# A hybrid decoder step: one sample-state product per head over 64 token rows in two slots, instead of two products over 32 rows in one slot

## The edit

`vblk` becomes twice as wide: 8 blocks of 128 columns instead of 4, one for each sequence, over all 64 rows. The mask `own_seq`, and the VectorE instruction that builds `vblk`, grow with it from 64x512 to 64x1024 elements. TensorE does, for each head, still two matmuls of 512 columns, but each over all 64 rows. The one for sequences 0 to 3 stays in its slot, and no longer waits for the prompt's states (`s_st`); the one for sequences 4 to 7 moves to the next slot, behind that slot's level, and keeps that wait, as it writes the bank that the prompt's states are read from.

```diff
-        own_seq = sb("own_seq", [SMP, NB // 2])
+        own_seq = sb("own_seq", [SMP, NB])
...
-("vblk", [SMP, NB // 2, P]))
+("vblk", [SMP, NB, P]))
...
             def g_sample(r, h):
-                if h:
-                    return
                 pe.wait_ge(s_vb, r + 1)
                 pe.wait_ge(s_ktc, 2 * r + 2)
-                pe.wait_ge(s_st, r + 1)
-                for half in range(2):
-
-                    rows = slice(half * SMP // 2, (half + 1) * SMP // 2)
-                    pe.matmul(A[3 - half][:, :], khT[rows, TT, :], vblk[rows, :, :].rearrange("p b v -> p (b v)"),
-                              start=True, stop=True).then_inc(s_dss, 1)
+                if h:
+                    pe.wait_ge(s_st, r + 1)
+                pe.matmul(A[3 - h][:, :], khT[0:SMP, TT, :], vblk[:, 4 * h:4 * h + 4, :].rearrange("p b v -> p (b v)"),
+                          start=True, stop=True).then_inc(s_dss, 1)
...
-                done(dve.tensor_tensor(vblk[:], RV[r // 2 % 2][0:SMP, TT, e:e + P].unsqueeze(1).to_broadcast([SMP, NB // 2, P]),
-                                       own_seq[:].unsqueeze(2).to_broadcast([SMP, NB // 2, P]), ALU.mult), s_vb)
+                done(dve.tensor_tensor(vblk[:], RV[r // 2 % 2][0:SMP, TT, e:e + P].unsqueeze(1).to_broadcast([SMP, NB, P]),
+                                       own_seq[:].unsqueeze(2).to_broadcast([SMP, NB, P]), ALU.mult), s_vb)
...
-    own = (np.arange(SMP)[:, None] // NT % (NB // 2) == np.arange(NB // 2)[None]).astype(np.float32)
+    own = (np.arange(SMP)[:, None] // NT == np.arange(NB)[None]).astype(np.float32)
```

More of the change, by code:

```diff
@@ L407, in program @@
             ("kt0", [P, TOK + SMP]), ("kt1", [P, TOK + SMP]), ("att", [P, TOK]), ("kh", [P, TOK]), ("eb", [P, TOK]),
-            ("qh", [P, TOK]), ("khT", [P, TT + 1, P]), ("S", [P, TT, P]), ("S0", [P, NB, P]), ("S1", [P, NB, P]), ("vblk", [SMP, NB // 2, P]))
+            ("qh", [P, TOK]), ("khT", [P, TT + 1, P]), ("S", [P, TT, P]), ("S0", [P, NB, P]), ("S1", [P, NB, P]), ("vblk", [SMP, NB, P]))
         B, KR, QS, RV, D, QTL, KTL = [b0, b1], [kr0, kr1], [qs0, qs1], [rv0, rv1], [D0, D1, D2], [qt0, qt1], [kt0, kt1]
```

## What the kernel has to compute

```python
S, o = lax.scan(step, s0, (prep(q), prep(k), prep(v), prep(logf)))
# of which the state of each sequence, after its 8 tokens:
    b_last = b[:, -1]
    S = jnp.exp(b_last)[..., None] * S + jnp.einsum(
        'bshk,bshv->bhkv', kc * jnp.exp(b_last[:, None] - b), vc)
```

## Baseline

| | |
|---|---|
| time, median of 3 runs | 1276.8 us (1275.51 to 1278.29) |
| the profiled execution | 1276.8 us, its span 1275.0 us |
| TensorE (PE) busy | 1182.6 us, 93% of the span |
| VectorE (DVE) busy | 728.5 us, 57% |
| ScalarE (ACT) busy | 535.4 us, 42% |
| GpSimd (POOL) busy | 182.7 us, 14% |
| last chain of work: PE / DVE / ACT | 50% / 11% / 2% of the span |
| HGRN2 heads run at about | 355 to 515 us and 545 to 700 us of the span |

### Its profile

The page is one execution under the profiler, slowest core; times in us unless marked ns, Lnnn a source line. Parts: engine busy times, 40 slices in busy tenths (PEclk is TensorE's granted clock), DMA queues, the critical chain, the costliest instruction groups (busy, mean ns, idle before and its releaser), DMA issues.

```text
span 1275.0 us, 22074 instructions
## 1 busy us (share of the span) xinstructions
PE 1182.6 (93%) x8733; PEld 1115.2 (87%) x8733; DVE 728.5 (57%) x1549; ACT 535.4 (42%) x993; POOL 182.7 (14%) x144
## 2 busy tenths in 40 slices
PE   5799999988998998988989999979999999999996
PEld 4699977877888887988978999869999999999996
DVE  5733466646476677387576555464644636546464
ACT  3423346666554454564544323344232232322324
POOL 1400000000132223033221001042010110110100
PEclk9899989989999998999998999979999999999998
DMA  9777412021322230302221228302223223222202
GB/s 309 210 188 267 159 34 67 34 67 34 111 80 69 69 99 4 109 29 91 78 68 53 79 87 273 95 6 81 86 69 98 81 85 100 67 77 89 67 34 75
DMA packets 121258, 120.45 MB, mean 94 GB/s; under 512 B 19268, under 2 KB 111132, under 8 KB 120869
## 3 DMA queue, kind: packets, MB, share of 16 engines
q1 hardware_dynamic: 121157, 119.06, 29.6%
HBM read 109.22 MB, written 11.80 MB: 95 GB/s over the span
## 4 chain that ended last, share of the span: by engine, by line
PE 50%; DVE 11%; ACT 2%; issue 1%; POOL 0%; DVEq 0%; ACTq 0%; POOLq 0%
PE PS L767 43%; PE PS L726 2%; DVE wR L1302 1%; DVE qt L1460 1%; DVE att L1478 1%; PE PS L882 1%; DVE kt L1461 1%; PE PS L928 1%; PE PS L935 1%; DVE xhat L1270 1%; PE PS L925 1%; DVE S L1510 0%; DVE b L1367 0%; DVE S L1501 0%; DVE tmp L1286 0%
## 5 line engine op out<-in xcount | busy, mean ns | idle before, releaser
L767 PE MATMUL PS<-hR,wR 128*128 128x288 f32 x3744 | 538.1, 302 | 1.9 <-ACT tmp L1072 1.0
L767 PEld LDWEIGHTS PS<-hR,wR 128*128 128x128 f32 x3744 | 514.0, 192 | 11.6 <-issue 6.4
L767 PE MATMUL PS<-actR,wR 128*128 128x288 f32 x1920 | 258.6, 295 | 1.8 <-DVE actR L1444 1.8
L767 PEld LDWEIGHTS PS<-actR,wR 128*128 128x128 f32 x1920 | 255.4, 188 | 2.9 <-DVE actR L1444 2.0
L1302 DVE TENSOR_TENSOR wR<-raw,wR 128x512 fp32r<-128x512 f32 x256 | 202.8, 792 | 86.9 <-ACT wR L997 79.8
L997 ACT ACTIVATE wR<-raw 128x512 fp32r<-128x512 f32 x256 | 161.8, 632 | 140.6 <-PE PS L767 132.9
L1607 POOL TENSOR_TENSOR D<-b 128x512 f32<-128x512 f32 (+1 forms) x56 | 68.3, 1219 | 508.2 <-PE PS L855 285.3
L1634 POOL TENSOR_TENSOR actR<-tmp,actR 128x576 fp32r<-128x576 f32 x32 | 46.2, 1445 | 304.8 <-DVE actR L1355 304.8
L1355 DVE CAST actR<-tmp 128x576 fp32r<-128x576 f32 x32 | 15.2, 476 | 129.5 <-ACT tmp L1091 129.5
L726 PE MATMUL PS<-wR,hR 128*128 128x256 f32 x600 | 80.7, 291 | 1.1 <-ACT rv L1065 0.5
L882 PE MATMUL PS<-qt,kt 128*128 128x64 f32 x448 | 60.3, 279 | 22.2 <-DVE qt L1460 19.0
(11 more groups left out here) (212 smaller groups left out, 1284.7 us busy)
## 6 DMA issues: line engine op xcount, KB each, us to landing
raw<-in_w_in SPq DMA_DIRECT2D x26, 1024.0 KB, 5.3
raw<-in_w_up SPq DMA_DIRECT2D x16, 1024.0 KB, 5.6
raw<-in_w_down SPq DMA_DIRECT2D x16, 1024.0 KB, 5.0
mid<-in_w_ada SPq DMA_DIRECT2D x12, 1024.0 KB, 5.3
ada<-in_w_ada SPq DMA_DIRECT2D x8, 1024.0 KB, 12.0
raw<-in_w_in SPq DMA_DIRECT2D x16, 256.0 KB, 6.0
S<-in_state_hgrn SPq DMA_DIRECT2D x8, 512.0 KB, 4.2
out_hgrn_sample<-S SPq DMA_DIRECT2D x8, 512.0 KB, 5.9
```

Of the source, the lines that this page charges most:

```text
L767: mm = pe.matmul(PS[:, 2 * x.pair + h, 0:HALF], weights(x, w, k, col), rhs[r], start=(k == 0 and n == 0), stop=(k == last and n == 2))
```

## Measured

Change in run time: +0.85%.

The kernel after the change takes 1287.0 us (median of 4 runs, 1285.41 to 1288.15), against 1276.2 us for the kernel before (4 runs, 1273.94 to 1278.29): 10.9 us more. The ratio is 1.0085, with a 95% interval of 1.0062 to 1.0107. The profiled execution has a span of 1285.1 us (1275.0 us before).

The account below looks back on a forecast made before the run. TensorE and VectorE take turns around the change, so work added to either mostly reaches the end. Sum: 5.6 (TensorE) + 3 (build) - 2 (hidden) - 1 (dropped wait) = 5.6 us, from 1276.8 to 1282.4 us, range 1278.3 to 1288.0.

Parts of the forecast that it names:

- The 32-row products overlap, and 64-row products don't: TensorE's two sample products per head: four records fit in 1.06 us only by overlapping in separate array rows; in sequence 1.7 us.
- TensorE pays 0.7 us more per head, 5.6 us in all: TensorE's sample products over 64 rows share the array's rows and can't overlap: about 0.7 us more per head, 5.6 for eight.
- The dropped wait gives back 1 us, and 2 us are hidden where TensorE waits for VectorE: TensorE's waits: dropping the prompt's states wait returns 1 us, at most 1.4; some 2 us of TensorE's extra are hidden.
- VectorE's build grows by 8 us, and 3 us of it show: VectorE's value-block build doubles: 0.7 to 1.25 us more per head, about 8 in all, some 3 showing where TensorE waits.
- The way to no slower: 32-row products don't overlap, TensorE gains 1.4 us of waits, VectorE's extra fills idle time: about 1276 us; same 0.17, faster 0.05.

## Review

### Why the prediction was right in direction and too small

The main cause: the two 32-row products of a head ran at the same time in different rows of TensorE's array, and over 64 rows they can't. TensorE's part of the change alone (products over 64 rows, the old narrow build) made the kernel 7.4 us slower, ratio 1.0058 (1.0038 to 1.0078), of the 10.9 us of the whole. The second cause is VectorE's wider build: alone it cost 4.4 us, ratio 1.0034 (1.0019 to 1.005). With TensorE's part alone the executions also had a lower mean granted clock, 0.960 in place of 0.963, and the table below sets these parts beside each other.

The prediction said slower, by 5.6 us, to 1282.4 us with a range of 1278.3 to 1288.0. The kernel took 1287.0 us: inside the range, the loss nearly double of the sum. Its steps:

**The 32-row products overlap, and 64-row products don't: right.** It was inferred from four records fitting in 1.06 us of the chain though each lasts 587 to 692 ns, and from a price by columns taken from another product. The trace shows it outright: the records start in pairs, 7 ns apart (36 ns in the second pair of three heads). With both products put on rows 0 to 31, and nothing else changed, the pairs were gone, the four records took 1.91 us instead of 1.06 us, and the kernel was slower by a ratio of 1.0035 (1.0012 to 1.0059). The Trainium skill ("TensorE: Matmul & The Clock Gate", "Why this matters for your kernels") says that matmuls of few rows, put at different multiples of 32 partitions, run at once, while a 32-row matmul alone takes as long as one over 128 rows. The trace agrees for 32 against 64 rows: 429 ns from record to record at both.

**TensorE pays 0.7 us more per head, 5.6 us in all: the first mis-sized term.** It is 1.05 us, 8.4 us in all at full clock. The 0.43 us a record for 512 columns was right, 429 ns inside a group. But I set four such steps, 1.7 us without a beginning and an end, against a measured group that has both: the first step of a group is mostly 533 ns and the last 517 to 520 ns. Four records in one group are 1.91 us, and the change makes two groups of 1.05 us. In the profiled execution two of the 16 groups fell in stretches at the lower granted clock and took 2.0 us each.

**The dropped wait gives back 1 us, and 2 us are hidden where TensorE waits for VectorE: right in kind, the sizes can't be told apart.** TensorE's waits in these stretches fell from 29.4 to 26.7 us. That looks like the 3 us, but it is what is left after the wider build has added to the waits, and the prediction's three terms on waits (3 us of build that show, less 2, less 1) come to nothing. With the products over 64 rows and the narrow build the waits fell to 23.8 us, by 5.6 us: TensorE's later products hide more than was set. The wait of the sample product for the prompt's states (1.4 us) went, and the wait for masked copies fell from 4.3 to 1.4 us, while the wait for operands rose from 19.0 to 20.3 us.

**VectorE's build grows by 8 us, and 3 us of it show: the second mis-sized term, in both factors.** The build grew by 0.53 us a head, from 8.9 to 13.1 us in all, 4.2 us. I doubled the whole median of 1.25 us, of which only 0.68 us go by columns. The other 0.56 us is time in which the build is held up by a GpSimd instruction that started before it (the last section has the rows), and it is paid once, whatever the width. But the share that reaches the end is not three eighths either. The wider build alone cost 4.4 us (2.4 to 6.4) for 4.2 us, and building the block three times cost 12.5 us (ratio 1.0098, 1.007 to 1.0127; 8.9 to 16.2 us) for 10.9 us. That all of it reaches the end isn't shown: TensorE's waits rose by 2.0 and by 6.7 us in these two kernels, about half and six tenths. The build lies two slots ahead of its reader, but VectorE works with hardly any idle time from it to the prompt's states, and TensorE's sample product waits on those; with three builds it did so seven times, 5.2 us, instead of twice, 1.4 us. I had held on to slack there even after the result, and expected at most 1.5 us from the wider build alone. What fell is that step, that distance in the program is slack in time.

**The way to no slower: did not occur.** It needed 32-row products that don't overlap, and a VectorE with idle time for all of the build. The runs refute both.

**What the sum left out: the granted clock.** The mean granted clock of an execution was measured with its time. It was 0.963 over 27 executions of the kernel before and 0.960 over 5 of the kernel after. It was 0.962 with the wider build alone, 0.960 with the 64-row products alone, 0.960 with both products on the same rows, 0.957 with both 64-row products in one slot, and 0.959 with the block built three times. An estimate of what that costs is the span times what is missing to 1: 47.6 us before and 51.7 us after, 4.1 us more. It holds as far as TensorE sets the pace. The table has the differences from the kernel before, in us. The products are taken at full clock, and the waits are TensorE's at 355 to 712 us of the one profiled execution. The last two rows have the clock against 17 further executions of the kernel before.

| | products | waits | clock (estimate) | together | measured |
|---|---|---|---|---|---|
| the whole change | 8.4 | -2.7 | 4.1 | 9.8 | 10.9 |
| 64-row products, narrow build | 8.4 | -5.6 | 4.2 | 7.0 | 7.4 |
| wide build, 32-row products | 0 | 2.0 | 1.0 | 3.0 | 4.4 |
| both 32-row products on the same rows | 6.8 | -2.9 | 3.6 | 7.5 | 4.5 |
| both 64-row products in one slot, wide build | 6.7 | -4.3 | 7.3 | 9.7 | 9.1 |
| narrow build three times | 0 | 6.7 | 4.5 | 11.2 | 12.5 |
| narrow build for head 0 only | 0 | -2.7 | -0.1 | -2.8 | -2.4 |

So some 4 of the 10.9 us go with a lower granted clock. All four kernels without overlapping products had less of it than the kernel before, but so had the one with three builds, and what lowers it isn't shown. Adding the whole 4.2 us of the build to the 8.4 us of products and taking off the dropped wait would give 11.2 us, near the 10.9 us, but by luck: it leaves out the clock and most of the waits that went.

The two halves run alone add up to 11.8 us. Moving the second product to a slot of its own is a small part: with both 64-row products in one slot the kernel was still slower than the one before by a ratio of 1.0071 (1.0045 to 1.0097), 9.1 us.

What stays open: what lowers the granted clock, and how much of it is chance in runs as few as these. The same-rows kernel lost 4.5 us where the table has 7.5 us, at the upper end of its interval of 1.5 to 7.5 us; its executions scattered from 1276.7 to 1287.7 us, their clocks from 0.953 to 0.963.

### What to carry to other kernels

Products of few rows that lie in different 32-row parts of the array can be one product in time, as the two of 32 rows are here: before merging them into a fuller-looking one, look whether their records start in pairs. When a term is priced from steps, put the beginning and end of a group into both sides or into neither, and split an instruction's duration in what goes by its size and what it pays once. Where two engines take turns with hardly any idle time, half or more of the work added to either can reach the end, however many slots ahead of its reader it stands. And compare the granted clock of all executions before differences of under 1% are given to causes.

### What the runs showed of the hardware that I had not expected

A TensorE group of 512-column `f32` records runs at 429 ns a record inside, but its first step is 533 ns in most groups (503 to 505 ns in some) and its last 517 to 520 ns, so a group costs 0.16 to 0.19 us over its steps. This holds for 32 rows as for 64; what the time goes into wasn't tried.

A VectorE `TENSOR_TENSOR` that starts while GpSimd runs one of its own takes longer by the time that GpSimd's still has to run, less 0.14 us, and not at a slower rate. In the kernel before, where GpSimd's instruction ends 0.71 us after the build starts, the build takes 1.25 us:

```profile
372.92 1.05 POOL L1607 TENSOR_TENSOR D<-b 128x512 f32<-128x512 f32 x1 [0.98 <-DVE kt L1461]
...
373.26 1.25 DVE L1491 TENSOR_TENSOR vblk<-rv,own_seq 64x512 f32<-64x512 f32 x1
```

A head without such company, in the same kernel, takes 0.69 us:

```profile
486.83 0.69 DVE L1491 TENSOR_TENSOR vblk<-rv,own_seq 64x512 f32<-64x512 f32 x1
```

At twice the width the two are 1.78 and 1.22 us: the difference stays at 0.56 us, because GpSimd's instruction starts at nearly the same distance ahead of the build in the six heads in which it runs. With other distances the delay is another. Here GpSimd still has 0.97 us to run in the first case and 0.50 us in the second, and the VectorE instructions take 0.83 and 0.36 us longer than the same ones alone:

```profile
480.18 0.42 DVE L1461 TENSOR_TENSOR kt<-kr,D 128x256 f32<-128x256 f32 x1
...
482.23 1.21 POOL L1607 TENSOR_TENSOR D<-b 128x576 f32<-128x576 f32 x1
482.47 1.25 DVE L1461 TENSOR_TENSOR kt<-kr,D 128x256 f32<-128x256 f32 x1
...
483.86 1.65 POOL L1607 TENSOR_TENSOR D<-b 128x576 f32<-128x576 f32 x1 [0.42 <-DVE kt L1461]
...
485.02 0.81 DVE L1460 TENSOR_TENSOR qt<-qs,D 128x288 f32<-128x288 f32 x1
...
487.55 0.46 DVE L1460 TENSOR_TENSOR qt<-qs,D 128x288 f32<-128x288 f32 x1
```

So it does in all 29 instructions of this kernel that build `qt`, `kt`, `kh` or `vblk` and start with more than 0.2 us of GpSimd's left: the delays lie between 0.34 and 1.12 us, each within 0.01 us of that rule.
